# Row factors of a transformer layer spread over partitions through device memory instead of by products with diagonals

## The chip, the cores and the metric
The kernel runs on the 8 cores of one Trainium2 chip, each on its own share of the rows, with no exchange between them. The metric is the device time in microseconds (us) of the slowest core. One execution was profiled; its trace shows every instruction of TensorE (PE), VectorE (DVE), ScalarE (ACT) and GpSimd (POOL), the DMA instructions that SyncE (SP) issues, and the landing of each transfer.

## The reference
One layer on 2048 rows of 1024 columns, in float32. All of it is three parts, each closed by a norm and a sum with the row before it:

```python
h = _rmsnorm(x, norm_mix_pre[l]);  proj = h @ w_in[l]           # q, k, v, u: 512 columns each
q, k = _rope(q, cos, sin), _rope(k, cos, sin)
o_attn = _diff_attention(q, k, v, lam)                          # 4 heads, difference of two causal softmaxes
o_pool = _multiscale_pool(u, pool_w[l], pool_scale[l])          # sliding means over 2, 4, 8, 16 rows
x = x + _rmsnorm(concatenate([o_attn, o_pool]) @ w_out[l], norm_mix_post[l])
h = _rmsnorm(x, norm_cross_pre[l]);  m = _rmsnorm(mem, norm_mem[l])   # mem: 256 rows
...                                                             # attention of h on m, 4 heads
z = square(relu(h @ w_up[l])) @ w_down[l]
x = x + _rmsnorm(z, norm_mlp_post[l])
```

`_rmsnorm(x, g)` is `x * rsqrt(mean(x * x) + EPS) * g`: each row has one factor, the reciprocal of its root mean square.

## The kernel before
Each core computes the keys and values of all 2048 rows and the rest for 256 rows of its own. The program is written out by hand, instruction by instruction and engine by engine; what sets the order is each engine's own list and semaphores between them. Nothing is planned by a scheduler.

Every float32 product is made of three products of a high and a low part (`product`, L155). ScalarE makes the high part of an operand, VectorE subtracts it to make the low part.

The stages that matter here are the first ones. Keys and values are made for tiles of 128 rows: the first four together, then the own queries (`queries`), then the pool input u (`pool_input`, L1477), then tiles 4 to 15 one after the other, each with its keys (`keys(t)`), the transposes of the keys before them, score products in the gaps, and its values. The first of tile 4's keys are behind `pe.wait_ge(q_lo_done, 2)` (L1590), since they go into the bank of the transposed queries.

The weights are applied to rows of x that are not yet normalized. A row's factor (`rstd`, one column of 128 for each tile, made on GpSimd by `inverse_rms` from sums of squares of ScalarE) multiplies the result afterwards. Where rows lie on partitions, as in the rotation of keys and queries (`rotate`), the column serves as it is. In two places rows lie along the free dimension, so the factors are needed as a row that stands on all 128 partitions:

- u is computed transposed, for the core's 2 x (16 + 128) rows, the 16 being the rows ahead that the sliding means need. `own_rstd_b` (128 x 288) multiplies it (`u_scale`, L1045).
- The memory is loaded transposed into `mem_raw`, and multiplied by `mem_rstd_b` (128 x 256) and the gain before it is split into `mT_hi` and `mT_lo` (L1237 to L1254).

Both are made by a product: VectorE multiplies the identity with the column (`diagonal`, L1081), TensorE multiplies a matrix of ones with the diagonal (L1492 to L1499 and L1596 to L1603), and ScalarE copies the result out of its bank (L798, L820).

`pool_input` also holds the transposes of the rotated queries. It runs over 8 blocks k of 12 products each. `QUERY_TRANSPOSE_AFTER` (L56) says behind which blocks the transposes of the two query tiles go. ScalarE (`q_high`) and VectorE (`q_low`) split what they leave.

SyncE issues all transfers, in one list, on one hardware queue. Where it waits for a semaphore, all later transfers wait too.

Of the kernel before, what the change touches and what calls it, by code (L numbers as in the profile page):

```python
# [16 lines left out]
F32 = mybir.dt.float32  # L17
# [35 lines left out]
TOGETHER = 4  # L53
Q_AFTER = U_AFTER = TOGETHER - 1
KEY_TRANSPOSE_AFTER = {1: 0, 3: 1, 5: 2}
QUERY_TRANSPOSE_AFTER = {3: 0, 5: 1}  # L56
ROTATIONS = [("k", t) for t in range(Q_AFTER + 1)] + [("q", 0), ("q", 1)] + [("k", t) for t in range(Q_AFTER + 1, TILES)]
ROTATION = {what: n for n, what in enumerate(ROTATIONS)}

# [118 lines left out]


def build(nc, a, out):  # L180
    with ExitStack() as stack:
        def sb(name, shape, dtype=F32):
            return stack.enter_context(nc.sbuf_tensor(name, shape, dtype))

        def sem(name):
            return stack.enter_context(nc.semaphore(name))
# [44 lines left out]
        y_hi = place("y_hi", SIDE, 11776, GROUPS, TOK, dtype=F32R)  # L231
        y_lo = place("y_lo", SIDE, 12800, GROUPS, TOK, dtype=F32R)

        diag = place("diag", SIDE, 11776, 3, P)
        own_cos = place("own_cos", SIDE, 12160, 2, HD)
        own_sin = place("own_sin", SIDE, 12288, 2, HD)
        own_rstd_b = place("own_rstd_b", SIDE, 12416, OWN)
# [11 lines left out]
        pw_hi = in_keys("pw_hi", 6, BANK, GROUPS, P, dtype=F32R)  # L249
        pw_lo = in_keys("pw_lo", 7, 0, GROUPS, P, dtype=F32R)  # L250

        mem_diag = place("mem_diag", SIDE, 7680, 2, P)
        mem_rstd_b = place("mem_rstd_b", SIDE, 7936, MEM)
        o_n = place("o_n", SIDE, 8192, 2, AW)
        o_junk = place("o_junk", SIDE, 9216, VD)
# [98 lines left out]
        w_hi_done, w_lo_done = sem("w_hi_done"), sem("w_lo_done")  # L354
        ms_done, eps_done, rstd_done = sem("ms_done"), sem("eps_done"), sem("rstd_done")
        q_mm, u_mm, k_mm, v_mm = sem("q_mm"), sem("u_mm"), sem("k_mm"), sem("v_mm")
        diag_done, spread_mm, spread_copied = sem("diag_done"), sem("spread_mm"), sem("spread_copied")
        rope_step, rope_done = sem("rope_step"), sem("rope_done")
        qT_mm, q_hi_done, q_lo_done = sem("qT_mm"), sem("q_hi_done"), sem("q_lo_done")
        kT_mm, k_hi_done, k_lo_done = sem("kT_mm"), sem("k_hi_done"), sem("k_lo_done")  # L360
# [94 lines left out]
        with nc.Block() as block:  # L455

            @block.sync
            def _(sp):
# [52 lines left out]
                for t in range(TOGETHER, TILES):  # L511
                    if t > TOGETHER:
                        tile_load(t)
                    row_load(("key", t))
                    table_load(t)
                    if t == U_AFTER + 2:
                        sp.wait_ge(u_mm, 1)
                        sp.dma_start(pw_raw, a["pool_w"].rearrange("g p n -> p g n")).then_inc(pool_in, 16)
                        sp.dma_start(inv_count, a["inv_count"].partition_broadcast(P).rearrange(
                            "p (g r n) -> p g r n", g=GROUPS, n=P)).then_inc(pool_in, 16)  # L520
                        sp.dma_start(mask, a["mask"]).then_inc(mask_in, 16)
                    if ("mem", t - MEM_AFTER) in STAT:
                        row_load(("mem", t - MEM_AFTER))
# [100 lines left out]
            def _(act):  # L624
# [167 lines left out]
                for t in range(TOGETHER, TILES):  # L792
                    if t < TILES - 1:
                        x_split(t + 1)
                        row_square(("key", t + 1))
                    if t == U_AFTER + 1:
                        act.wait_ge(spread_mm, 1)
                        act.activation(own_rstd_b, ps[:, SPREAD_BANK, :OWN], ACT.Copy).then_inc(spread_copied, 1)  # L798
                        act.wait_ge(small_in, 16 * 7)
                    if TOGETHER < t < TILES - 1 and not late_keys(t - 1):  # L800
                        k_high(t - 1)
                    if t == 6:
                        act.wait_ge(lam_step, 2)
                        act.activation(lam_exp[:], lam_dot[:], ACT.Exp).then_inc(lam_exp_done, 1)
                    if t == 5:
                        act.wait_ge(pool_in, 32)
                        act.activation(pw_hi, pw_raw, ACT.Copy).then_inc(pw_hi_done, 1)
                    if t == 6:
                        act.wait_ge(pooled_step, 3)
                        act.activation(d_hi, pooled.rearrange("p g r n -> p g (r n)"), ACT.Copy).then_inc(d_hi_done, 1)  # L810
                    if t == 7:
                        act.wait_ge(y_mm, 1)
                        for g in range(GROUPS):
                            done = act.activation(y_hi[:, g], ps[:, 6 + g // 2, g % 2 * TOK:(g % 2 + 1) * TOK],
                                                  ACT.Copy, scale=pool_scale[:, g:g + 1])
                        done.then_inc(y_hi_done, 1)
                    gap(t, W_K)
                    if t == TILES - 2:
                        act.wait_ge(spread_mm, 2)
                        act.activation(mem_rstd_b, ps[:, AT_BANK, :MEM], ACT.Copy).then_inc(spread_copied, 1)  # L820
                        act.wait_ge(value_mm, A_STEPS)
                        act.activation(o_n[:, 0], ps[:, O_BANK], ACT.Copy).then_inc(o_copied, 1)
                        k_high(t)
                        k_high(t + 1)
                        value_rows_copy(t)
                        act.wait_ge(k_mm, TILES)
                        for n in range(2):
# [12 lines left out]
                    if t == TILES - 2:  # L840
                        split(0)
                        act.wait_ge(o_copied, 1)
                        for head in range(HEADS):
                            o_squares(0, head)
# [140 lines left out]
            def _(dve):  # L985
# [58 lines left out]

                def u_scale():  # L1045
                    dve.wait_ge(u_mm, 1)
                    dve.wait_ge(spread_copied, 1)
                    for g in range(GROUPS):
                        done = dve.tensor_tensor(u_a[:, g].rearrange("p r n -> p (r n)"), ps[:, U_BANK[g], :OWN],
                                                 own_rstd_b, ALU.mult)  # L1050
# [14 lines left out]
                def pool_means():  # L1065
# [11 lines left out]
                            mine = pooled[:, n:GROUPS:2, r]  # L1077
                            done = dve.tensor_tensor(mine, buffer[:, n:GROUPS:2, r, HALO:], mine, ALU.subtract)
                    done.then_inc(pooled_step, 1)

                def diagonal(target, stat, rows=P):  # L1081
                    dve.wait_ge(rstd_done, stat + 1)
                    dve.tensor_scalar(target, ident[:rows, :rows], rstd[:rows, stat:stat + 1], None, ALU.mult
                                      ).then_inc(diag_done, 1)

                def row_max(row, ns=None):

# [96 lines left out]
                dve.wait_ge(q_mm, KD)  # L1184
                for r in range(2):
                    rotate(ROTATION["q", r], Q_BANK[r], STAT["own", r], own_cos[:, r], own_sin[:, r])
                diagonal(diag[:, 0], STAT["own", 0])
                diagonal(diag[:, 1], STAT["own", 1])
                diagonal(diag[:2 * HALO, 2, :2 * HALO], STAT["own", 2], 2 * HALO)
                x_low(TOGETHER)  # L1190
                for r in range(2):
                    q_low(r)
                for t in range(TOGETHER, TILES):
# [37 lines left out]
                    gap(t, W_V)  # L1231
                    if late_keys(t - 1):
                        k_low(t - 1)
                    if t == TILES - 3:
                        for n in range(MT):
                            diagonal(mem_diag[:, n], STAT["mem", n])
                    if t == TILES - 2:  # L1237
                        dve.wait_ge(memT_in, 16)
                        dve.wait_ge(spread_copied, 2)
                        for k in range(KD):  # L1240
                            if k == 2:
                                k_low(t)
# [180 lines left out]
            def _(pe):  # L1423
# [53 lines left out]
                def pool_input():  # L1477
# [11 lines left out]
                            pe.wait_ge(rope_done, n + 1)  # L1489
                            transpose_rotated(Q_BANK[r], rotated[n % 2]).then_inc(qT_mm, 1)  # L1490
                    last.then_inc(u_mm, 1)
                    pe.wait_ge(const_done, 3)  # L1492
                    pe.wait_ge(diag_done, 3)
                    for r in range(2):
                        pe.matmul(ps[:, SPREAD_BANK, r * SPAN:r * SPAN + HALO], ones[:2 * HALO],
                                  diag[:2 * HALO, 2, r * HALO:(r + 1) * HALO], start=True, stop=True)
                        last = pe.matmul(ps[:, SPREAD_BANK, r * SPAN + HALO:(r + 1) * SPAN], ones[:], diag[:, r], start=True,
                                         stop=True)
                    last.then_inc(spread_mm, 1)  # L1499

                def transpose_rotated(bank, source):
                    for h in range(HEADS):
# [12 lines left out]
                def scores(row, ns=None):  # L1515
                    h, r, c = row
                    i = ROW[row]
                    for n in ns or range(CHUNKS[r]):
# [4 lines left out]
                        if i == ROW[0, 1, 0]:  # L1523
                            pe.wait_ge(k_lo_done, 4 * n + 4)
                        if (i, bank) == (ROW[0, 1, 0], AT_BANK):
                            pe.wait_ge(spread_copied, 2)
                        if (i, bank) == (ROW[0, 1, 0], k_bank(TILES - 1)):
                            pe.wait_ge(rope_done, len(ROTATIONS))
                        if (i, bank) == (ROW[0, 1, 1], O_BANK):
# [61 lines left out]
                for t in range(TOGETHER, TILES):  # L1591
                    if t < TILES - 1:
                        keys(t)
                    if TOGETHER < t < TILES - 1 and not late_keys(t - 1):
                        k_transpose(t - 1)
                    if t == TILES - 2:  # L1596

                        pe.wait_ge(diag_done, 3 + MT)
                        pe.wait_ge(aT_copied, A_STEPS)
                        for n in range(MT):  # L1600
                            last = pe.matmul(ps[:, AT_BANK, n * P:(n + 1) * P], ones[:], mem_diag[:, n],
                                             start=True, stop=True)
                        last.then_inc(spread_mm, 1)  # L1603
                    if t == FIRST_GAP:
                        pe.wait_ge(y_lo_done, 1)
                    gap(t, W_K)
# [345 lines left out]
```

## Time and profile before

| | |
|---|---|
| three runs | 590.01 us median (589.93 to 590.99) |
| the profiled execution | 590.48 us, of it 588.7 us span on the slowest core |
| TensorE busy | 580.5 us |
| VectorE, ScalarE, GpSimd busy | 380.1, 308.7, 35.6 us |
| hardware DMA queue | 90.60 MB, 53.0% of 16 engines' span |

The span goes from the first to the last instruction, and the time has some 1.8 us around it. Busy times are shares of the whole span; a chain of waits shows which engine the end depended on at each moment.

### The profile page before, as it was taken

How to read it: one execution, taken by the hardware profiler on the slowest of the kernel's cores; microseconds unless marked ns; L12 is line 12 of the kernel's file. 1: busy time of each engine (PE TensorE's matmuls, PEld its weight loads, DVE VectorE, ACT ScalarE, POOL GpSimd, SP SyncE). 2: the span in 40 equal slices, each digit the busy share in tenths (PEclk: the TensorE clock that was granted, in tenths of full speed). 3: DMA queues.
4: the chain of work that ended last, by engine and by line, in shares of the span. 5: the costliest groups of instructions: out<-in, count | busy, mean ns of one | idle time of the engine just before them, and what ended most of it. 6: DMA issues, size and time to landing. Idle time of an engine off the chain costs nothing.

```text
span 588.7 us, 8048 instructions; the slowest of 8 cores (587.3 to 588.7 us)
## 1 busy us (share of the span) xinstructions
PE 580.5 (99%) x3174; PEld 502.7 (85%) x3174; DVE 380.1 (65%) x554; ACT 308.7 (52%) x507; POOL 35.6 (6%) x83
## 2 busy tenths in 40 slices
PE   9999999999999999999999999999999999999995
PEld 8888988888888888899988899988888888888884
DVE  3587857645755548998756866647674755655634
ACT  5658643534555444767764754545645435335322
POOL 0113000000001000000002000000001000000001
PEclk9999999999999999999999999999999999999999
DMA  8996373333233333542388493562697676686501
GB/s 235 305 315 196 91 218 99 77 110 89 67 122 85 81 88 109 144 144 72 87 263 238 167 284 106 135 188 71 195 251 198 177 217 179 178 219 175 143 1 71
DMA packets 24725, 91.11 MB, mean 155 GB/s; under 512 B 6736, under 2 KB 7760, under 8 KB 17904
## 3 DMA queue, kind: packets, MB, share of 16 engines
q1 hardware_dynamic: 24688, 90.60, 53.0%
q8 instruction: 25, 0.41, 0.3%
q14 instruction: 12, 0.10, 0.1%
HBM read 89.54 MB, written 1.05 MB: 154 GB/s over the span
## 4 chain that ended last, share of the span: by engine, by line
PE 95%; DVE 2%; DMA 1%; ACT 1%; issue 0%; DVEq 0%; POOLq 0%; SPq 0%; POOL 0%; ACTq 0%
PE banks L157 23%; PE banks L159 23%; PE banks L158 23%; PE banks L1840 8%; PE banks L1836 5%; PE banks L1556 4%; PE banks L1546 2%; PE banks L1536 1%; PE banks L1537 1%; PE banks L1503 1%; PE banks L1834 1%; DMA keys_raw<-in_head 1%; PE banks L1689 1%; DVE attention_small L1096 0%; DVE mT_lo L1252 0%; DVE ring_lo L1257 0%
## 5 line engine op out<-in xcount | busy, mean ns | idle before, releaser
L1257 DVE TENSOR_TENSOR ring_lo<-raws,ring_hi 128x2048 fp32r<-128x2048 f32 x52 | 117.6, 2288 | 32.7 <-ACT ring_hi L756 32.5
L756 ACT ACTIVATE ring_hi<-raws 128x2048 fp32r<-128x2048 f32 x52 | 97.9, 1914 | 5.8 <-DMA raws<-in_stream 3.8
L157 PE MATMUL banks<-w_lo,x_hi 128*128 128x512 f32 x192 | 75.9, 395 | 0.0
L159 PE MATMUL banks<-w_hi,x_lo 128*128 128x512 f32 x192 | 74.9, 390 | 0.0
L158 PE MATMUL banks<-w_hi,x_hi 128*128 128x512 f32 x192 | 74.8, 390 | 0.0
L1840 PE MATMUL banks<-hT,ring_hi 128*128 128x512 f32 x210 | 53.6, 393 | 0.0
L157 PE MATMUL banks<-ring_lo,act_hi 128*128 128x512 f32 x128 | 49.8, 389 | 0.0
L158 PE MATMUL banks<-ring_hi,act_hi 128*128 128x512 f32 x128 | 49.8, 389 | 0.0
L159 PE MATMUL banks<-ring_hi,act_lo 128*128 128x512 f32 x128 | 49.8, 389 | 0.0
L1840 PEld LDWEIGHTS banks<-hT,ring_hi 128*128 128x128 f32 x210 | 37.5, 189 | 6.5
L159 PEld LDWEIGHTS banks<-w_hi,x_lo 128*128 128x128 f32 x192 | 36.0, 188 | 7.7
L158 PEld LDWEIGHTS banks<-w_hi,x_hi 128*128 128x128 f32 x192 | 36.1, 188 | 7.2
L157 PEld LDWEIGHTS banks<-w_lo,x_hi 128*128 128x128 f32 x192 | 36.1, 188 | 7.2
L968 ACT ACTIVATE relu<-banks 128x512 f32<-128x512 f32 x15 | 8.9, 597 | 60.6 <-PE banks L1840 60.6
L688 ACT ACTIVATE kst<-banks 64x512 fp32r<-64x512 f32 x32 | 18.9, 591 | 30.4 <-PE banks L1503 30.0
L1836 PEld LDWEIGHTS banks<-hT,ring_lo 128*128 128x128 f32 x240 | 32.7, 190 | 2.3
L1041 DVE TENSOR_TENSOR kst<-banks,kst 64x512 fp32r<-64x512 f32 x32 | 22.0, 689 | 17.7 <-ACT kst L688 17.2
L1836 PE MATMUL banks<-hT,ring_lo 128*128 128x256 f32 x240 | 33.5, 282 | 0.0
L1404 DVE TENSOR_TENSOR up_sum<-relu,banks 128x512 f32<-128x512 f32 x15 | 10.3, 686 | 32.9 <-ACT relu L968 32.9
L670 ACT ACTIVATE v_all<-banks,rstd 128x512 f32<-128x512 f32 x16 | 10.7, 690 | 38.8 <-PE banks L159 38.8
L158 PEld LDWEIGHTS banks<-ring_hi,act_hi 128*128 128x128 f32 x128 | 24.0, 188 | 5.0
L157 PEld LDWEIGHTS banks<-ring_lo,act_hi 128*128 128x128 f32 x128 | 24.0, 188 | 5.0
(249 smaller groups left out, 1310.3 us busy)
## 6 DMA issues: line engine op xcount, KB each, us to landing
raws<-in_stream SPq DMA_DIRECT2D x52, 1024.0 KB, 5.7
x_raw<-in_xT SPq DMA_DIRECT2D x12, 512.0 KB, 3.6
x_row<-in_x SPq DMA_DIRECT2D x12, 512.0 KB, 5.5
keys_raw<-in_head SPq DMA_DIRECT2D x8, 512.0 KB, 10.2
keys_raw<-in_w_in SPq DMA_DIRECT2D x8, 512.0 KB, 10.0
first_rows<-in_first_rows SPq DMA_DIRECT2D x4, 576.0 KB, 14.2
v_raw<-in_w_in SPq DMA_DIRECT2D x4, 512.0 KB, 15.8
own_raw<-in_own_xT SPq DMA_DIRECT2D x4, 288.0 KB, 12.0
```

The lines of the kernel that those rows point to most:

```text
L157: pe.matmul(out, w_hi, x_lo, start=start, stop=False)
L158: pe.matmul(out, w_hi, x_hi, start=False, stop=False)
L159: return pe.matmul(out, w_lo, x_hi, start=False, stop=stop)
L670: act.activation(v_all[:, t], ps[:, v_bank(t)], ACT.Copy, scale=rstd[:, stat:stat + 1]).then_inc(v_copied, 1)
L688: done = act.activation(kst[part, c:COMPS:2, t], by_block(ps[part, 2]), ACT.Copy)
L756: act.activation(ring_hi[ring_slot(j)], raws[raw_slot(j)], ACT.Copy).then_inc(ring_hi_done, 1)
L1041: done = dve.tensor_tensor(kst[other, c:COMPS:2, t], by_block(ps[part, 2]), f32(kst[part, c:COMPS:2, t]), ALU.subtract)
L1257: dve.tensor_tensor(ring_lo[ring_slot(j)], raws[raw_slot(j)], f32(ring_hi[ring_slot(j)]), ALU.subtract).then_inc(ring_lo_done, 1)
L1546: last = pe.transpose(ps[:, AT_BANK, j * P:(j + 1) * P], e0(h, r)[:, n, j * P:(j + 1) * P], ident[:])
L1556: last = pe.matmul(block_, aT(step)[:, j], v_all[:, 4 * n + j, h * VD:(h + 1) * VD], start=(n == 0 and j == 0), stop=(n == CHUNKS[r] - 1 a ...
L1836: pe.matmul(bank[:, :TOK], lo[:, k, cols], hT_hi[:, k], start=False, stop=False)
L1840: last = pe.matmul(bank, hi[:, k, cols], hT[:, k], start=False, stop=(k == KD - 1))
```

## The change
The products with diagonals, the diagonals and the copies go. Instead SyncE stores the columns of factors into a scratch row in device memory (`factor_rows`, 288 + 256 numbers), waits for the stores of the own factors (of the memory factors before it reads them), and loads the row back onto all partitions. The own factors go behind the tables of tile 4; the memory factors are stored behind the tables of tile 12, and loaded behind those of tile 14, after the score products of the core's first 128 rows, whose operand `q1` lies in the place that `mem_rstd_b` takes. `u_scale` and the scaling of the memory wait for the loads. The query transposes go behind blocks 2 and 4 of the pool input, where they went behind 3 and 5.

```diff
-QUERY_TRANSPOSE_AFTER = {3: 0, 5: 1}
+QUERY_TRANSPOSE_AFTER = {2: 0, 4: 1}
...
+    factor_rows = nc.dram_tensor("factor_rows", (OWN + MEM,), F32, kind="Internal").ap()
...
                     row_load(("key", t))
                     table_load(t)
+                    if t == TOGETHER:
+                        sp.wait_ge(rstd_done, STAT["own", 2] + 1)
+                        for r in range(2):
+                            n = STAT["own", r]
+                            sp.dma_start(factor_rows[r * SPAN + HALO:(r + 1) * SPAN].unsqueeze(1), rstd[:, n:n + 1]
+                                         ).then_inc(own_factors_out, 16)
+                            n = STAT["own", 2]
+                            sp.dma_start(factor_rows[r * SPAN:r * SPAN + HALO].unsqueeze(1),
+                                         rstd[r * HALO:(r + 1) * HALO, n:n + 1]).then_inc(own_factors_out, 16)
+                        sp.wait_ge(own_factors_out, 64)
+                        sp.dma_start(own_rstd_b, factor_rows[:OWN].partition_broadcast(P)).then_inc(own_factors_in, 16)
+                    if t == TILES - 4:
+                        sp.wait_ge(rstd_done, STAT["mem", MT - 1] + 1)
+                        for n in range(MT):
+                            stat = STAT["mem", n]
+                            sp.dma_start(factor_rows[OWN + n * P:OWN + (n + 1) * P].unsqueeze(1), rstd[:, stat:stat + 1]
+                                         ).then_inc(mem_factors_out, 16)
+                    if t == TILES - 2:
+                        sp.wait_ge(scores_mm, A_CHUNKS)
+                        sp.wait_ge(mem_factors_out, 16 * MT)
+                        sp.dma_start(mem_rstd_b, factor_rows[OWN:].partition_broadcast(P)).then_inc(mem_factors_in, 16)
...
-                        act.wait_ge(spread_mm, 1)
-                        act.activation(own_rstd_b, ps[:, SPREAD_BANK, :OWN], ACT.Copy).then_inc(spread_copied, 1)
...
-                        act.wait_ge(spread_mm, 2)
-                        act.activation(mem_rstd_b, ps[:, AT_BANK, :MEM], ACT.Copy).then_inc(spread_copied, 1)
...
-                    dve.wait_ge(spread_copied, 1)
+                    dve.wait_ge(own_factors_in, 16)
...
-                diagonal(diag[:, 0], STAT["own", 0])
-                diagonal(diag[:, 1], STAT["own", 1])
-                diagonal(diag[:2 * HALO, 2, :2 * HALO], STAT["own", 2], 2 * HALO)
...
-                        for n in range(MT):
-                            diagonal(mem_diag[:, n], STAT["mem", n])
...
-                        dve.wait_ge(spread_copied, 2)
+                        dve.wait_ge(mem_factors_in, 16)
...
-                    pe.wait_ge(diag_done, 3)
-                    for r in range(2):
-                        pe.matmul(ps[:, SPREAD_BANK, r * SPAN:r * SPAN + HALO], ones[:2 * HALO],
-                                  diag[:2 * HALO, 2, r * HALO:(r + 1) * HALO], start=True, stop=True)
-                        last = pe.matmul(ps[:, SPREAD_BANK, r * SPAN + HALO:(r + 1) * SPAN], ones[:], diag[:, r], start=True,
-                                         stop=True)
-                    last.then_inc(spread_mm, 1)
...
-                            pe.wait_ge(spread_copied, 2)
+                            pe.wait_ge(aT_copied, A_STEPS)
...
-                        pe.wait_ge(aT_copied, A_STEPS)
-                        for n in range(MT):
-                            last = pe.matmul(ps[:, AT_BANK, n * P:(n + 1) * P], ones[:], mem_diag[:, n],
-                                             start=True, stop=True)
-                        last.then_inc(spread_mm, 1)
```

On TensorE, in block 2 of the pool input (`own_hi` and `own_lo` are the core's rows, `w_hi` the weights, `rotated` a rotated query tile), a piece of the difference:

```order
 L158 MATMUL banks<-own_hi,w_hi_2_75 128x288
 L159 MATMUL banks<-own_hi,w_lo_2_107 128x288
+L1501 MATMUL banks<-ident,rotated_147 128x128 x4
 L157 MATMUL banks<-own_lo,w_hi_3_76 128x288
 L158 MATMUL banks<-own_hi,w_hi_3_76 128x288
```

The four transposes of the first query tile stand one block of 12 products sooner, and so do those of the second.

On TensorE, at the end of the pool input, ahead of the keys of tile 4 (whose first products read `w_lo_0` and `x_hi`):

```order
 L158 MATMUL banks<-own_hi,w_hi_7_80 128x288
 L159 MATMUL banks<-own_hi,w_lo_7_112 128x288
-L1495 MATMUL banks<-diag,ones 128x16
-L1497 MATMUL banks<-diag,ones 128x128
-L1495 MATMUL banks<-diag,ones 128x16
-L1497 MATMUL banks<-diag,ones 128x128
 L157 MATMUL banks<-w_lo_0_81,x_hi_138 128x512
 L158 MATMUL banks<-w_hi_0_49,x_hi_138 128x512
```

The keys now follow the last product of the pool input.

On SyncE, behind the tables of tile 4 and ahead of the load of x for tile 5 (L472), with the semaphores that an issue waits for:

```order
 L477 DMA tables<-in_rope_cos 128x64
 L478 DMA tables<-in_rope_sin 128x64
+L520 DMA factor_rows<-rstd 128x1 [waits rstd_done]
+L523 DMA factor_rows<-rstd 16x1
+L520 DMA factor_rows<-rstd 128x1
+L523 DMA factor_rows<-rstd 16x1
+L526 DMA own_rstd_b<-factor_rows 128x288 [waits own_factors_out]
 L472 DMA x_raw<-in_xT 128x1024 [waits x_lo_done]
 L483 DMA x_row<-in_x 128x1024 [waits ms_done]
```

Four stores and a load stand ahead of it, with a wait for the stores between them.

## Rows read from the trace of the kernel before

**Rows 1.** The page, parts 1 and 4: busy time of engines; the chain by engine.
```profile
PE 580.5 (99%) x3174; PEld 502.7 (85%) x3174; DVE 380.1 (65%) x554; ACT 308.7 (52%) x507; POOL 35.6 (6%) x83
...
PE 95%; DVE 2%; DMA 1%; ACT 1%; issue 0%; DVEq 0%; POOLq 0%; SPq 0%; POOL 0%; ACTq 0%
```

**Rows 2.** List of waits of TensorE, whole span: waiting line, releaser: us, times, longest.
```profile
PE banks L1574 <- POOL eps_c L570: 1.0, 1, 1.0
...
PE banks L157 <- DVE ring_lo L1257: 0.2, 1, 0.2
```

**Rows 3.** Chain, 75 to 81 us: start us, us, what.
```profile
75.62 0.44 PE banks L1503 x4
...
79.24 0.32 PE banks L1495 x2
...
80.72 0.24 PE banks L157
```

**Rows 4.** Chain, 218.5 to 223.8 us.
```profile
219.29 0.45 PE banks L1601 x4
219.74 0.23 PE banks L157
...
223.19 0.44 PE banks L1503 x4
```

**Rows 5.** Timeline of VectorE, 53 to 110 us: start us, us, what, [idle before].
```profile
68.80 0.69 DVE L1025 TENSOR_TENSOR rotated<-rotated,rope_b 128x512 f32<-128x512 f32 x1
...
70.97 0.69 DVE L1025 TENSOR_TENSOR rotated<-rotated,rope_b 128x512 f32<-128x512 f32 x1
...
78.54 1.39 DVE L1032 SCALAR_TENSOR_TENSOR q<-banks,q 64x512 fp32r<-64x512 f32 x2 [2.22 <-ACT q L680]
...
81.28 1.55 DVE L1049 TENSOR_TENSOR u_a<-banks,own_rstd_b 128x288 f32<-128x288 f32 x4
86.23 0.75 DVE L1013 SCALAR_TENSOR_TENSOR rotated<-banks,rstd,tables 128x512 f32<-128x512 f32 x1 [3.40 <-PE banks L159]
...
87.80 0.69 DVE L1025 TENSOR_TENSOR rotated<-rotated,rope_b 128x512 f32<-128x512 f32 x1
```

**Rows 6.** Timeline of ScalarE, 53 to 110 us.
```profile
76.10 2.41 ACT L680 ACTIVATE q<-banks 64x512 fp32r<-64x512 f32 x4 [1.21 <-PE banks L1503]
```

**Rows 7.** Timeline of GpSimd, 53 to 110 us.
```profile
54.67 0.54 POOL L580 TENSOR_TENSOR rstd<-mean_eps,minus_half 32x1 f32<-32x1 f32 x1
```

**Rows 8.** Timeline of SyncE's issues, 53 to 110 us.
```profile
61.16 1.41 SPq L478 DMA_DIRECT2D tables<-in_rope_sin  x1
73.42 0.33 SPq L472 DMA_DIRECT2D x_raw<-in_xT  x1
```

**Rows 9.** DMA issues: target, source, count, KB each, median us to landing.
```profile
x_raw<-in_xT SPq DMA_DIRECT2D x12, 512.0 KB, 3.6
...
own_rows<-in_halo_x SPq DMA_DIRECT2D x1, 128.0 KB, 15.6
...
gain_mix_pre<-in_norm_mix_pre SPq DMA_DIRECT2D x1, 4.0 KB, 1.8
```

**Rows 10.** Windows: us, busy of each engine (count), PE clock, DMA share, GB/s.
```profile
66.00:68.00 2.00, 2.00 (x17) 2.00 (x16) 1.63 (x4) 2.00 (x4) 0.00 (x0) 1.00 0.07 17
```

**Rows 11.** Timeline of SyncE's issues, 185 to 260 us.
```profile
192.96 0.43 SPq L478 DMA_DIRECT2D tables<-in_rope_sin  x1
```

**Rows 12.** Timeline of VectorE, 185 to 260 us.
```profile
221.19 1.39 DVE L1041 TENSOR_TENSOR kst<-banks,kst 64x512 fp32r<-64x512 f32 x2
223.08 0.88 DVE L1246 SCALAR_TENSOR_TENSOR mem_raw<-mem_raw,gain_mem,mem_rstd_b 128x256 f32<-128x256 f32 x2 [0.51 <-DMA mem_raw<-in_memT]
```

**Rows 13.** Chain, 231 to 241 us.
```profile
231.40 0.25 PE banks L159
...
240.87 0.36 PE banks L157
```

**Rows 14.** Chain, 84 to 92.5 us.
```profile
91.63 0.23 PE banks L157
```

More of the change, by code:

```diff
@@ L232, in build @@
         y_lo = place("y_lo", SIDE, 12800, GROUPS, TOK, dtype=F32R)
-        diag = place("diag", SIDE, 11776, 3, P)
         own_cos = place("own_cos", SIDE, 12160, 2, HD)
@@ L250, in build @@
         pw_lo = in_keys("pw_lo", 7, 0, GROUPS, P, dtype=F32R)
-        mem_diag = place("mem_diag", SIDE, 7680, 2, P)
         mem_rstd_b = place("mem_rstd_b", SIDE, 7936, MEM)
@@ L356, in build @@
         q_mm, u_mm, k_mm, v_mm = sem("q_mm"), sem("u_mm"), sem("k_mm"), sem("v_mm")
-        diag_done, spread_mm, spread_copied = sem("diag_done"), sem("spread_mm"), sem("spread_copied")
+        own_factors_out, own_factors_in = sem("own_factors_out"), sem("own_factors_in")
+        mem_factors_out, mem_factors_in = sem("mem_factors_out"), sem("mem_factors_in")
         rope_step, rope_done = sem("rope_step"), sem("rope_done")
@@ L1079, in pool_means @@
                     done.then_inc(pooled_step, 1)
[L1081 to L1084, printed above, removed]
                 def row_max(row, ns=None):
@@ L1233, in _ @@
                         k_low(t - 1)
-                    if t == TILES - 3:
-                        for n in range(MT):
-                            diagonal(mem_diag[:, n], STAT["mem", n])
                     if t == TILES - 2:
                         dve.wait_ge(memT_in, 16)
-                        dve.wait_ge(spread_copied, 2)
+                        dve.wait_ge(mem_factors_in, 16)
                         for k in range(KD):
@@ L1491, in pool_input @@
                     last.then_inc(u_mm, 1)
-                    pe.wait_ge(const_done, 3)
-                    pe.wait_ge(diag_done, 3)
-                    for r in range(2):
-                        pe.matmul(ps[:, SPREAD_BANK, r * SPAN:r * SPAN + HALO], ones[:2 * HALO],
-                                  diag[:2 * HALO, 2, r * HALO:(r + 1) * HALO], start=True, stop=True)
-                        last = pe.matmul(ps[:, SPREAD_BANK, r * SPAN + HALO:(r + 1) * SPAN], ones[:], diag[:, r], start=True,
-                                         stop=True)
-                    last.then_inc(spread_mm, 1)
                 def transpose_rotated(bank, source):
@@ L1595, in _ @@
                         k_transpose(t - 1)
-                    if t == TILES - 2:
-                        pe.wait_ge(diag_done, 3 + MT)
-                        pe.wait_ge(aT_copied, A_STEPS)
-                        for n in range(MT):
-                            last = pe.matmul(ps[:, AT_BANK, n * P:(n + 1) * P], ones[:], mem_diag[:, n],
-                                             start=True, stop=True)
-                        last.then_inc(spread_mm, 1)
                     if t == FIRST_GAP:
```

## The prediction
> **What bounds the kernel now.** First the page's busy times and its chain of work that ended last: TensorE (PE) is busy for 99% of the span and carries 95% of the chain [rows 1]. A share near 100% can hide waits, so next the list of waits of PE: four in the whole span, 1.7 us together, the longest at the start [rows 2]. So in the stages that the change touches, an instruction fewer on PE is time off the end, unless it uncovers a wait. What is asked of each edit is therefore whether it lies on PE, and, if it does not, which PE work hides it and for how long.
>
> Then the chain, in order of time, at the two places where products with diagonals stand. After the last product of the pool input PE goes on at 79.24 with the spread of the own factors, and the key projection of tile 4 starts at 80.72 [rows 3]. After the key transposes of tile 13 comes the spread of the memory factors at 219.29, and the key projection of tile 15 starts at 219.74 [rows 4]. In both, rows follow each other with no gap, and none of them is a wait.
>
> **What the change removes.** The own spread: four matmuls (of two passes each) between 79.24 and 80.72, that is 1.48 us [rows 3]. The memory spread: two matmuls, 0.45 us [rows 4]. Sum on PE: 1.93 us. The 1.48 is long for its work: the memory pair has two full 128x128 products in 0.45, the own group two such and two with 16 columns, which at the price of a full one would be 0.90 together. If the difference (0.58) were a change of weights that the next matmul pays anyway, the gain would be 0.90 + 0.45 = 1.35. I take 1.93, since the start of the following product is what the chain shows, and keep 1.35 for the range.
>
> Off PE go five diagonals on VectorE and two copies on ScalarE. Both engines idle around the first place (VectorE for 3.40 us before the rotation at 86.23 [rows 5], ScalarE for 1.21 us before the copy at 76.10 [rows 6]) and wait for PE there, so I put them at nothing. They cannot cost time; a gain from them is bounded by what waits there for VectorE, and PE does not wait.
>
> **The transposes that move.** PE may only start key tile 4 when the split of the transposed queries is done, since its bank holds them. VectorE ends the second split at 78.54 + 1.39 = 79.93 [rows 5]. Now PE comes there at 80.72 and does not wait. Without the spread it would come at 79.24 and wait 0.7 us. The move prevents that: one step of the pool input is (79.24 - 76.06) / 2 = 1.59 us [rows 3], so the second transposes start three steps and 0.44 before 79.24, at 74.03, and the first at 74.03 - 3.18 - 0.44 = 70.41. Both find their source: the first rotation ends at 68.80 + 0.69 = 69.49, the second at 70.97 + 0.69 = 71.66 [rows 5]. Then ScalarE copies for 2.41 us [rows 6] from 74.47 + 0.05 to 76.93 (the first tile's copy, from 70.9, is out of its way by 73.3), and VectorE's split of 1.39 ends at about 78.4. PE arrives at 79.24: 0.8 us to spare. On PE itself the move costs nothing, the same eight transposes between the same products.
>
> **What the change adds.** Own factors: SyncE (SP) waits for the factors, the last of which GpSimd ends at 54.67 + 0.54 [rows 7], and issues four stores of single columns behind the tables of tile 4, at 61.16 + 1.41 = 62.57 [rows 8]. At 0.33 to 1.41 us an issue [rows 8] the last is out between 63.9 and 68.2. No row shows a store of 4-byte pieces, so their landing is bounded: below by the smallest load in as many pieces, 1.8 us; above by the slowest small load, 15.6 us, in the crowded beginning [rows 9]. That is between 65.7 and 83.8. The place is nearer to the first: the DMA engines are busy for only 0.07 of the stretch from 66 to 68 [rows 10]. I take the late issue with the short landing, 70.0, and 3.6 us (a load of over three times the bytes [rows 9]) for the broadcast back: own_rstd_b stands at about 74. It is wanted when the pool input is through, at 79.24. Behind the waiting SP stands the load of x for tile 5, which went at 73.42 [rows 8]; stores that land at 70 don't hold it.
>
> Memory factors: two stores two tiles ahead, and a broadcast behind the tables of tile 14, which SP issues at 192.96 [rows 11]. It waits for the stores and for score products that PE has ahead of tile 13. mem_rstd_b is wanted at 223.08 [rows 12], some 30 us later, nearly twice the slowest landing of 15.6 [rows 9]: nothing, unless that cover shrinks to half.
>
> **Where it could stall next.** With the memory spread gone PE reaches the key transposes of tile 14 0.45 us sooner, at 222.74 in the old clock, not 223.19 [rows 4]. They need the split of tile 13's keys out of the same bank, which ends at 221.19 + 1.39 = 222.58 [rows 12]. That holds with 0.1 us to spare, so at most a tenth is lost. Then comes the stretch in which the chain leaves PE for VectorE: from 231.65 (the end of the product at 231.40) over the splits of memory to 240.87, with 0.2 us of wait on PE [rows 2, 13]. It starts from the end of a PE product, so it begins 1.93 us sooner as a whole.
>
> **Sum.** The profiled execution took 590.48 us, span 588.7 and 1.8 around it: 590.48 - 1.93 = 588.55. The median of the three runs is 0.47 lower, 590.01, so on that scale **588.1 us**, 0.33% less. About 0.2%, or 1.2 us, is what a measurement of this kernel can tell from no change.
>
> **The rivals.**
> *The query split still ends last.* If the transposes or copies come later than worked out, PE waits up to the 0.7 us that it would have waited without the move: 588.8. Against it stand 0.8 us to spare; for it, that this path runs over three engines. Chance 0.07.
> *The gain is given back in the memory stretch.* Between 223 and 240 ScalarE and VectorE alternate, and VectorE waits 0.51 us at 223.08 for the load of the memory rows [rows 12]. If that load did not come sooner with the rest, VectorE would run late by up to 1.93 and PE with it: 588.1 to 590.0, no change. Against it: the load is issued when tile 15's split lets it, which follows PE's key transposes of tile 12 and loses the memory diagonals ahead of it. Chance 0.13.
> *Slower: SP is stuck behind the stores.* Tile 5's keys start on PE at 91.63 [rows 14], at 90.15 after the change, and need the rotation of tile 4 (86.23 to 88.49, 2.26 us), ahead of it the scaling of u (1.55) [rows 5], and ahead of that the split of x of tile 5 (a copy and a subtraction, at most the 2.41 + 1.39 of a query tile [rows 5, 6]), whose load takes 3.6 [rows 9]: the load must go at 90.15 - 2.26 - 1.55 - 3.80 - 3.6 = 78.9, and the stores must have landed at about 78.5, 8 us after I expect them. From there PE is late by as much. At the upper end, 83.8, that is 5.3 us: 593.4, slower by 0.6%. For it speaks only the crowded beginning, against it the empty queue. Chance 0.08. The Trainium skill states the rule behind it (DMA: Bandwidth & Descriptors, sections Anatomy of one DMA and Specifications), for transfers that GpSimd issues: most of the fixed 2 us is the wait for the receipt of its last byte, which "can cause a surprisingly long delay especially when the write target is HBM", and pieces under 512 bytes are read, changed and written back. No run here shows such a store yet.
>
> **How the numbers follow.** The forecast has 0.72; 588.1, or up to 588.7 if the own spread is worth only 0.90. Half of the first rival and the forecast are faster by over 0.2% (under 588.8): 0.76. The other half, the second rival and a small delay by the third are within: 0.17. Slower: 0.07. The range goes from 587.2 (the three runs lie 1.06 apart, and I allow most of that below) to 589.8, which takes in the first rival and much of the second; outside are the third, the end of the second and some below: under 0.2. The forecast's own range is 587.2 to 588.8.
>
> **What would show it.** In the new profile: key tile 4 starts right behind the last pool input product, near 79.2, with no wait on PE; the query splits end near 78.4; tile 5's x goes out near 73; u is scaled soon after 79.5; key tile 15 follows the transposes of tile 13 directly; from there all of PE stands 1.9 us earlier up to the end. The prediction is wrong if PE shows a wait at key tile 4, at key tile 5 (the stores) or between 223 and 241, or if the first matmul behind a removed group takes the 0.58 back.

## The result, and the profile after

The changed kernel took 604.64 us in the median, the kernel before 590.12 beside it: ratio 1.0238, interval 1.0224 to 1.0252. It is slower by 14.5 us, where 588.1 had been forecast. The profiled execution took 605.11 us, with a span of 603.3 on the slowest core, core 5; the other cores' spans are 592.5 to 598.7. One run of this kernel, and all but one of the experiment with the memory factors alone, were disturbed by a lower clock on some of the cores and are left out; the others of this kernel lie between 603.42 and 605.11 us (with it the median would be 604.88).

The page of core 5, which answers [rows 1]:

```profile
PE 584.0 (97%) x3162; PEld 504.4 (84%) x3162; DVE 379.0 (63%) x549; ACT 308.5 (51%) x505; POOL 32.9 (5%) x83
...
PE 84%; DMA 7%; DVE 4%; ACT 2%; SPq 1%; issue 1%; DVEq 0%; POOLq 0%; POOL 0%; ACTq 0%
```

Twelve instructions fewer on PE, and yet 3.5 us more of busy time; and PE's share of the chain fell from 95 to 84%, with 7% on DMA. The list of waits of PE, which answers [rows 2] (waiting line, releaser: us, times, longest):

```profile
PE banks L157 <- DVE rotated L1042: 5.9, 1, 5.9
PE banks L1554 <- ACT keys_tail L717: 4.4, 1, 4.4
PE banks L1544 <- DVE keys_tail L1133: 1.3, 1, 1.3
PE banks L1572 <- POOL eps_c L591: 1.0, 1, 1.0
```

The fourth was there before. The first three, 11.6 us, are new. The engines named there are only the last link. What they waited for is seen in the chain that ended last, 60 to 100 us (start, us, what):

```profile
65.38 16.52 DMA factor_rows<-rstd
...
82.28 7.76 DMA x_raw<-in_xT
...
92.05 1.55 DVE u_a L1066 x4
...
95.08 0.70 DVE rotated L1042
...
95.83 0.79 PE banks L157
```

The last column store went out at 65.38 and was confirmed 16.5 us later; forecast had been a landing at 70.0. Read on from there: the load of x for tile 5 leaves at 82.28, not at 73.42 [rows 8], its split and the scaling of u follow, then the rotation, and PE, done with tile 4 at 89.9, starts the keys of tile 5 at 95.83.

The second place is in the part of the memory factors. The issues of SyncE:

```profile
179.75 0.33 SPq L483 DMA_DIRECT2D x_row<-in_x  x1
...
181.07 0.90 SPq L531 DMA_DIRECT2D factor_rows<-rstd  x2
182.01 0.44 SPq L472 DMA_DIRECT2D x_raw<-in_xT  x1
```

ScalarE, a little later:

```profile
191.10 1.06 ACT L667 ACTIVATE x_row<-x_row 128x1024 f32<-128x1024 f32 x1 [10.33 <-DMA x_row<-in_x]
...
192.16 1.18 ACT L709 ACTIVATE kst<-banks 64x512 fp32r<-64x512 f32 x2
```

A row load that was issued 1.3 us ahead of the two stores lands 11.3 us after its issue. ScalarE stands still for it, and behind it, on its list, stands the copy of the transposed keys on which PE depends: hence the 4.4 and 1.3 us. Nobody wanted the memory factors yet. That it was the stores that held this load is argued here from the times alone; a load issued right behind such stores is measured below.

The third part of the loss is no wait. Windows around the first stop of PE (us, PE busy, PEld, DVE, ACT, POOL, granted clock, DMA share, GB/s):

```profile
84.00:92.00 8.00, 5.92 (x27) 4.56 (x25) 1.27 (x2) 1.80 (x3) 0.00 (x0) 1.00 0.99 213
92.00:96.00 4.00, 0.17 (x1) 0.17 (x2) 3.93 (x10) 1.19 (x3) 0.74 (x2) 0.82 0.92 363
96.00:100.00 4.00, 4.00 (x10) 3.13 (x11) 3.86 (x6) 2.30 (x4) 0.62 (x2) 0.50 0.35 127
100.00:104.00 4.00, 4.00 (x16) 3.15 (x15) 1.26 (x3) 0.00 (x0) 0.47 (x1) 0.83 0.23 61
104.00:108.00 4.00, 4.00 (x21) 3.36 (x20) 3.68 (x7) 1.81 (x3) 0.00 (x0) 1.00 0.54 211
```

After PE stood still from 89.9 to 95.8 the granted clock falls to 0.50, the level of 1.2 GHz, and 10 matmuls pass in 4 us, where 21 do at 2.4 GHz. Behind the second stop the same is seen:

```profile
194.00:198.00 4.00, 2.71 (x11) 2.42 (x12) 2.62 (x6) 1.87 (x5) 0.00 (x0) 0.50 0.44 38
198.00:202.00 4.00, 4.00 (x16) 3.24 (x15) 1.67 (x5) 1.39 (x4) 0.00 (x0) 0.71 0.38 125
```

The account of core 5 closes to about a microsecond: the waits give 11.6; busy time should have fallen by 1.93 from 580.5 to 578.6, and is 584.0, so the lower clock added some 5.4 us; 11.6 + 5.4 - 1.93 = 15.1, against a span that grew by 603.3 - 588.7 = 14.6. It can't be had closer, since the 580.5 is that of core 2, and PE's busy time before was 579.3 to 580.6 us over the eight cores.

### The profile page after: what moved, and what is told of

Same layout as the page of the kernel before. It is cut to its first block, busy times and chain, and to the rows that moved or that the text cites. A ratio compares the mean times of both kernels' runs of the same rounds, so it can differ in the third digit from the quotient of the medians.

```text
span 603.3 us, 8024 instructions; the slowest of 8 cores (592.5 to 603.3 us)
## 1 busy us (share of the span) xinstructions
PE 584.0 (97%) x3162; PEld 504.4 (84%) x3162; DVE 379.0 (63%) x549; ACT 308.5 (51%) x505; POOL 32.9 (5%) x83
## 4 chain that ended last, share of the span: by engine, by line
PE 84%; DMA 7%; DVE 4%; ACT 2%; SPq 1%; issue 1%; DVEq 0%; POOLq 0%; POOL 0%; ACTq 0%
PE banks L157 20%; PE banks L159 20%; PE banks L158 20%; PE banks L1830 8%; PE banks L1826 5%; PE banks L1554 3%; DMA factor_rows<-rstd 3%; PE banks L1544 2%; DMA x_row<-in_x 2%; PE banks L1535 1%; PE banks L1534 1%; DMA x_raw<-in_xT 1%; PE banks L1824 1%; PE banks L1501 1%; DMA keys_raw<-in_head 1%
## 5 line engine op out<-in xcount | busy, mean ns | idle before, releaser
L157 PE MATMUL banks<-w_lo,x_hi 128*128 128x512 f32 x192 | 77.3, 402 | 5.9 <-DVE rotated L1042 5.9
L157 PEld LDWEIGHTS banks<-w_lo,x_hi 128*128 128x128 f32 x192 | 36.9, 192 | 13.7 <-DVE rotated L1042 6.3
L1018 DVE TENSOR_TENSOR x_lo<-x_raw,x_hi 128x512 fp32r<-128x512 f32 x24 | 15.5, 688 | 26.7 <-ACT x_hi L685 26.7
L159 PEld LDWEIGHTS banks<-ring_hi,act_lo 128*128 128x128 f32 x128 | 24.0, 188 | 5.0
```

The lines of the kernel that those rows point to most:

```text
L157: pe.matmul(out, w_hi, x_lo, start=start, stop=False)
L159: return pe.matmul(out, w_lo, x_hi, start=False, stop=stop)
L1018: dve.tensor_tensor(x_lo[t % 2][:, ks], x_raw[:, ks], f32(x_hi[t % 2][:, ks]), ALU.subtract).then_inc(x_lo_done, 1)
```

## The experiments

**The halves apart.** The first kernel has the own factors through memory and the transposes moved, with the memory factors by products as before; the second the memory factors only; the third moves the transposes only.

> Of the change only the own factors go through device memory (with the moved query transposes); the memory factors are spread by products as before. If the wait of SyncE for the stores and the late load of tile 5 are the first half of the loss, TensorE waits 2 to 6 us before the keys of tile 5 and no longer around 185 to 200 us, and the time is 594 to 599 us. A rival that puts the loss on the memory factors says 588.5 us.

> Of the change only the memory factors go through device memory; own factors and query transposes are as before. If the two stores hold up the load of x ahead of or behind them, TensorE waits 3 to 6 us in the score gaps of tiles 12 and 13, and the time is 593 to 597 us. If only the wait of SyncE for the own factors costs, the time is 589.5 us, before less 0.45.

> Of the change only the query transposes are moved one block earlier; all factors are spread by products as before. The move should cost and gain nothing, 590.0 us, since TensorE arrives at the keys of tile 4 behind the own spread anyway. If the move is what stalls, this run is slower by several us.

| | us | ratio to before |
|---|---|---|
| own factors and transposes | 597.53 (595.75 to 597.8) | 1.0106, 1.0064 to 1.0147 |
| memory factors | 596.16 (one run) | |
| transposes | 590.34 | 0.9997, 0.9983 to 1.0011 |

The halves cost 7.4 and 6.0 us (the second from a single run), 13.4 of the 14.5 (their slowest cores differ), and the moved transposes by themselves nothing. Both times lie where they were expected. The wait of PE with the own factors alone, and then the chain with the memory factors alone:

```profile
PE banks L157 <- DVE rotated L1035: 6.2, 1, 6.2
```

```profile
174.59 18.39 DMA x_raw<-in_xT
```

That load of 512 KB went out right behind the two stores and took 18.39 us, where the median before was 3.6 [rows 9]. SyncE did not wait for these stores there: it went on and issued. So stores do harm to the transfers beside them, not only to SyncE when it waits for them.

**Is it SyncE's wait, or the stores?** The wait and the load of the factors were put behind the loads of tile 5 (own factors only):

```diff
-                        sp.wait_ge(own_factors_out, 64)
-                        sp.dma_start(own_rstd_b, ...)
...
+                    if t == TOGETHER + 1:
+                        sp.wait_ge(own_factors_out, 64)
+                        sp.dma_start(own_rstd_b, ...)
```

> As own_only (597.5 us), but SyncE waits for the stores and issues the spread back only after the loads of tile 5, not before them. If the loss comes only from SyncE standing still, tile 5's x lands in time, the factors some 5 us after the stores, and the time is 590 to 593 us. If the stores also hold what is queued behind them, as the trickle of packets behind two stores in store_shapes suggests, the load of tile 5 takes over 6 us and lands hardly sooner than the stores, and the time is 593 to 597 us.

Measured 596.22 us, ratio 1.0104 (1.0091 to 1.0117); with the wait in front it was 1.0106. The issue of x of tile 5, and who waited for what (core 1):

```profile
72.09 0.34 SPq L473 DMA_DIRECT2D x_raw<-in_xT  x1
```

```profile
ACT x_hi L677 <- DMA x_raw<-in_xT: 15.3, 2, 8.7
```

```profile
DVE u_a L1060 <- DMA own_rstd_b<-factor_rows: 4.6, 1, 4.6
```

x of tile 5 leaves at 72.09, sooner than before (73.42), and still ScalarE waits up to 8.7 us for it: the load is held though SyncE doesn't stand still. But PE doesn't wait for x last here. The chain that ended last runs over the factors:

```profile
62.83 15.49 DMA factor_rows<-rstd
...
78.34 12.99 DMA own_rstd_b<-factor_rows
```

The stores are confirmed after 15.49 us, the spread back takes another 12.99, and VectorE, with x of tile 5 split by then, waits 4.6 us more before it can scale u. On all eight cores u waited for the factors, for 3.4 to 5.5 us. So taking the wait away doesn't help, but the run doesn't show what the held load of x alone would have cost, since the spread went out later too. That stores nobody waits for cost time is shown by the memory factors alone.

**How slow is which store?** The kernel before, with trials behind its last output, one store at a time and each waited for:

```diff
+                def trial(n, dst, src):
+                    sp.dma_start(dst, src, allow_slow_non_contiguous=True).then_inc(trial_done, 16)
+                    sp.wait_ge(trial_done, 16 * (n + 1))
+                col = rstd[:, 0:1]
+                trial(0, packed0[:].unsqueeze(1), col)
+                trial(1, packed1[:].unsqueeze(1), col)
+                trial(2, apart64[:, 0:1], col)
...
+                trial(12, load_alone, a["x"][:P, :])
```

> The kernel before, with a row of transfers added behind the last store of the result, one after the other, each waited for by SyncE: stores of one column as 128 pieces of 4 bytes packed into 512 bytes of device memory (three times); the same pieces 64 and 512 bytes apart; 16 pieces of 4 bytes; 128 pieces of 32, 64 and 512 bytes; one piece of 512 bytes; the 128 pieces into one partition on the chip; a spread of 512 bytes to 128 partitions; a load of 512 KB alone, and the same load ahead of and behind two packed stores. What it computes is unchanged; only the landing times count. Theory A (4-byte stores that share a few lines of device memory are confirmed one after the other): packed stores land after some 10 to 14 us, as the 14.0 us in the changed kernel; 64 and 512 bytes apart they land after 2 to 3 us, 16 pieces after 2 to 3 us, 512-byte pieces and the single piece after about 2 us, the store into a partition on the chip after about 2 us. Rival B (any store of 4-byte pieces into device memory is slow, wherever the pieces lie): the spaced ones take 10 us or more too, the on-chip one 2 us. Rival C (the number of pieces is what costs): everything with 128 pieces takes 10 us or more, on the chip too, the 16 pieces and the single one 2 us. Rival D (the stores are quick by themselves, and were slow behind other traffic): all land within 3 us here. The load of 512 KB takes 3 to 5 us alone; if stores hold up the queue, more than 8 us with them.

The issues of core 4 and of core 5, its neighbour, for the second packed store, the stores 64 bytes apart and the load by itself:

```profile
601.33 0.33 SPq L582 DMA_DIRECT2D packed<-rstd  x1
615.01 1.72 SPq L582 DMA_DIRECT2D apart<-rstd  x2
...
643.60 0.33 SPq L582 DMA_DIRECT2D load_alone<-in_x  x1
647.90 0.33 SPq L600 DMA_DIRECT2D load_ahead<-in_x  x1
```

```profile
600.84 0.33 SPq L582 DMA_DIRECT2D packed<-rstd  x1
607.10 0.32 SPq L582 DMA_DIRECT2D apart<-rstd  x1
615.09 0.32 SPq L582 DMA_DIRECT2D apart<-rstd  x1
...
634.89 0.33 SPq L582 DMA_DIRECT2D load_alone<-in_x  x1
647.25 0.33 SPq L600 DMA_DIRECT2D load_ahead<-in_x  x1
```

From an issue to the next is a store with its wait. On core 4 128 packed pieces of 4 bytes took 13.68 us, and the two stores 64 and 512 bytes apart 1.40 each; adjacent pieces of 32 bytes 1.41, one piece of 512 bytes 1.08, a column into one partition on the chip 1.99. That is what the theory of a price by the piece wanted: (13.7 - 1.4) / 128 = 0.1 us each, and it rules out that every store to device memory, or every small piece, is slow. Sixteen packed pieces, for which it wanted 2 to 3 us, took 1.33 to 2.40 over the eight cores. The load of 512 KB behind two packed stores, with another load ahead of them, kept SyncE waiting for 15.2 to 18.3 us (18.3 on core 4), as expected far over the 8; by itself it took 3.4 to 4.0 of waiting on the four cores where it was quick.

The other cores correct the size. Core 5's second packed store was through in 6.26 us, and its store 64 bytes apart, which is quick on core 4, took 7.99: it ended at 615.09, when core 4's packed store did (615.01). Its load took 12.36 against 4.30, and core 4 was in a packed store until 643.60. (Each core's times count from its own first instruction. That those of neighbours can be laid side by side is read from such ends: in the four pairs the held quick store and the neighbour's packed one end within 0.2 us of each other.) In each of the four pairs of neighbours (0 and 1, 2 and 3, 4 and 5, 6 and 7) one core's load took 10.39 to 12.36 us while the other was storing, the other's 3.79 to 4.30. Over eight cores and three stores, 128 packed pieces took 6.26 to 7.46 us ten times and 11.24 to 13.95 fourteen times. So a packed store holds back the transfers of its neighbour too, and two at once look as if they shared their time: the 13.68 is what core 4's store took beside core 5's. Nearest to a store by itself is core 7's second, 7.13 us, beside which core 6 issued only the two spaced ones. The Trainium skill has a basis for it (HBM Reference, opening line and section Specifications (TRN2)): device memory is "Shared between NeuronCore pairs". The trace agrees that neighbours share something on the way to it; here it isn't bandwidth, since the DMA engines of core 4 moved 0 GB/s while its first packed store was open, and those of core 5 as little. Windows of core 4 (us, length, granted clock, DMA share, GB/s):

```profile
587.00:589.00 2.00, 0.50 0.04 0
589.00:595.00 6.00, 0.50 0.00 0
595.00:601.00 6.00, 0.50 0.00 0
```

The packets were all out by 589; the confirmation came at 601.3.

**What makes a store quick?** The same again with other numbers and distances of pieces.

> The kernel before with trials at the very end of its program, when all else is done: each store is issued by SP alone and waited for before the next. What is asked is which property of the column store makes it take 13.1 to 13.9 us, when 128 pieces of 4 bytes that lie 64 bytes apart take 1.40 us and 128 adjacent pieces of 32 bytes 1.41 us (both from the first such kernel). Theory A: the price goes by the pieces that share a unit of memory of 32 to 64 bytes, each piece of such a unit waiting for the one before it, anywhere in the run, so the time is about 1.4 us plus 0.1 us a piece: 128 packed pieces 13 to 14 us, 64 about 7.5, 32 about 4.5; pieces of 4 bytes 8 and 16 bytes apart still near 13, 32 bytes apart either 13 (unit of 64) or 1.4 (unit of 32); adjacent pieces of 8 and 16 bytes near 13 and those of 32 bytes 1.4. Rival B: the price goes with the span of memory that pieces share, 512 bytes for a whole packed store: then 8 bytes apart (a span of 1024 bytes) costs the same a piece, but 16 and 32 bytes apart, and adjacent pieces of 8 or 16 bytes, fall in steps, about to half each, rather than at one place: near 13, 7, 4, 1.4. Rival C: only pieces of 4 bytes that touch each other are slow: then everything but the packed ones takes 1.4 us. The packed column read back, 128 pieces of 4 bytes as a load, is without a forecast by A, B or C; if reading is slow too, 13 us, else about 2 us.

| trial | issue to next issue, us, 8 cores |
|---|---|
| 128 packed pieces of 4 bytes | 7.78 to 14.63 |
| 64 packed | 6.62 to 7.84 on six cores, 14.09 and 14.76 on two |
| 32 packed | 3.02 to 3.55 on six, 5.17 and 5.47 on two |
| 128 pieces of 4 bytes, 8 bytes apart | 4.96 to 7.37 |
| 16 bytes apart | 2.21 to 3.00 |
| 32 bytes apart | 1.40 to 1.44 on four, 1.79 to 3.50 on the four whose neighbour stored slowly then |
| adjacent pieces of 8 bytes | 3.75 to 6.06 |
| adjacent pieces of 16 bytes | 1.39 to 1.44 |
| adjacent pieces of 32 bytes | 1.40 to 1.44 on four, 3.50 to 4.00 on four likewise |

No theory comes through whole. A price by the piece, as it was put, fails: pieces 16 bytes apart took 2.21 to 3.00 us and adjacent pieces of 16 bytes 1.4, where it wanted near 13 for both. Whether 64 packed pieces cost half of 128 can't be read, since the neighbour was always storing too (on core 3 6.97 us after 7.80, with core 2 in a packed store of 14.41 meanwhile). That only touching 4-byte pieces are slow fails at 8 bytes apart. The steps of about a half with the distance (from 7 by 5 and 2.4 to 1.4) are those of the rival that goes by a shared span; but 16 adjacent bytes at once are quick, which it did not say. What serves as a rule: adjacent pieces of 16 bytes, or pieces of 4 bytes 32 bytes apart, were quick. Why packed ones are not stays open, as the trace doesn't show what a transfer does after its packets; nor was one core tried with its neighbour silent.

**The repair.** The columns are first laid as rows of one partition on the chip (into `ones`, no longer used), and the rows go to device memory as whole pieces (those of the memory factors a tile later than the columns went). One kernel has the transposes moved, one has them where they were:

```diff
+                        for n, rows in ((0, P), (1, P), (2, 2 * HALO)):
+                            sp.dma_start(ones[n:n + 1, :rows], rstd[:rows, stat:stat + 1], ...).then_inc(own_row, 16)
+                        sp.wait_ge(own_row, 48)
...
-                            sp.dma_start(factor_rows[r * SPAN + HALO:(r + 1) * SPAN].unsqueeze(1), rstd[:, n:n + 1]
+                            sp.dma_start(factor_rows[r * SPAN + HALO:(r + 1) * SPAN].unsqueeze(0), ones[r:r + 1, :]
```

> The changed kernel with one hop more: the columns of factors go first, in pieces of 4 bytes, into rows of single partitions on the chip (in ones, unused by then); from there each goes to device memory as one piece of 64 or 512 bytes, and is spread back as in the change. If only the form of the stores was wrong (theory A), the hops take about 2.0, 1.1 and 3 us as in the quiet of store_shapes, SyncE is free before 73 us, TensorE waits nowhere, and the time is what was forecast for the change, 588.1 us (587.6 to 588.7). If passing factors through device memory costs for another reason (a wait of SyncE for any round trip, or a clock that falls without the products), it stays above 592 us.

> As via_row, but the query transposes stay behind blocks 3 and 5 of the pool input as before the change. If the prediction's step on them holds, TensorE now waits 0.7 us for the second split of the queries before the keys of tile 4: 588.8 us, 0.7 above via_row. If the move is worth nothing, both are the same.

| | us | ratio to before |
|---|---|---|
| rows on the chip first | 588.44 | 0.9975, 0.9961 to 0.9988 |
| the same, transposes in the old place | 589.32 | 0.9985, 0.9976 to 0.9994 |

The first is faster than both kernels, though by only 0.25% against the kernel before. Its page and SyncE's issues (core 1):

```profile
PE 578.6 (99%) x3162; PEld 501.0 (85%) x3162; DVE 379.1 (65%) x549; ACT 308.7 (53%) x505; POOL 32.7 (6%) x83
```

```profile
66.30 1.81 SPq L521 DMA_DIRECT2D ones<-rstd  x3
...
72.49 0.34 SPq L527 DMA_DIRECT2D factor_rows<-ones  x1
73.69 0.35 SPq L530 DMA_DIRECT2D own_rstd_b<-factor_rows  x1
74.09 0.43 SPq L473 DMA_DIRECT2D x_raw<-in_xT  x1
```

The rows are confirmed 1.2 us after the last of their stores went out (72.49 to 73.69), where the columns took 16.5 on core 5. SyncE is free at 73.69, somewhat later than the 73 that were expected. PE's busy time is 577.6 to 578.8 us over the eight cores, some 1.7 less than before, and the new waits of PE are gone on all of them. So the loss came from the form of the stores, and not from the way through device memory as such. With the transposes in the old place one wait stands in PE's list:

```profile
PE banks L157 <- DVE q L1058: 0.7, 1, 0.7
```

## Why the prediction was wrong, point by point

**The own stores' landing: the step that failed.** The prediction bounded it between 65.7 and 83.8 and took 70.0, "since the place is nearer" to the quiet one: it went by how busy the DMA engines were. They were idle indeed (0 GB/s on core 5 from 72 to 82 us), and the stores took 16.5 us. The row chosen, a small load, says nothing of how a store is confirmed. On core 5 it ended at 81.91; over the eight cores it took 9.9 to 16.5 us, in each pair of neighbours one core 9.9 to 11.8 and the other 14.5 to 16.5. The upper end of the bound, 83.8, was nearly right; its chance was not.

**The third rival named the mechanism and its path,** SyncE behind the stores, then the load, the split, u, the rotation and key tile 5, with a point of decision at 78.5. It gave 0.08, and at most 593.4. Measured on that path: from the issue of the load to PE 95.83 - 82.28 = 13.55 us, against 3.6 + 3.80 + 1.55 + 2.26 = 11.21; the load took 7.76 instead of 3.6. What it left out is that the stores hold the loads beside them, so SyncE needn't wait for there to be a loss: with the memory factors alone it didn't, and 6.0 us were lost. The neighbour's stores seem to do so too. Core 4's were confirmed at 75.16 in the same profile, in time for the 78.5 of the rival, and its x left at once:

```profile
75.16 0.32 SPq L526 DMA_DIRECT2D own_rstd_b<-factor_rows  x1
75.53 0.43 SPq L472 DMA_DIRECT2D x_raw<-in_xT  x1
```

```profile
88.69 1.15 ACT L685 ACTIVATE x_hi<-x_raw 128x512 fp32r<-128x512 f32 x2 [12.05 <-DMA x_raw<-in_xT]
```

It arrived at 88.69, 13.2 us on. Core 5's stores were open until 81.9, and core 4's transfers picked up only then (us, length, granted clock, DMA share, GB/s):

```profile
76.00:82.00 6.00, 1.00 0.64 11
82.00:86.00 4.00, 1.00 0.83 92
86.00:89.00 3.00, 1.00 0.90 297
```

The quote from the Trainium skill (DMA: Bandwidth & Descriptors, section Anatomy of one DMA), a surprisingly long delay of the receipt when the target is device memory, stood beside that rival; the trace agrees, though the Trainium skill says it of transfers that GpSimd issues and these are SyncE's: for core 4's first packed store in the trials the packets were out within 1.6 us and the confirmation came after 13.9.

**The memory factors at "nothing": failed.** The 30 us of cover were there and the factors were not late. The cost came from the stores' effect on loads of x for other tiles, which the step didn't look at: 6.0 us alone, in one run.

**No term for the clock: missing.** A wait was taken to cost its length. On core 5 11.6 us of waits, in two places, drew some 5.4 us more at the granted clock of 0.50 and on its way back. With one stop each it was some 2.6 (own factors alone: 6.2 us of waiting, 581.6 busy where 580.5 - 1.48 was due) and 3.2 (memory factors alone: 3.6 us of waiting, 583.2 busy where 580.5 - 0.45 was due). Each of these is good to about a microsecond; a price by the stop fits them better than one by its length, and more isn't shown.

**What PE loses: right.** In the repaired kernel the key products follow the pool input at once, and the first of them takes the same 0.23 us as the next ones, so the whole 1.48 of the own spread was won and no 0.58 came back (chain of core 1):

```profile
78.70 0.13 PE banks L159
78.83 0.23 PE banks L157
79.06 0.23 PE banks L158
```

Its 588.44 us lies 0.3 above the 588.1 forecast for this change.

**The moved transposes: right.** On core 5 the second split ends at 76.72 + 1.39 = 78.11, forecast 78.4:

```profile
76.72 1.39 DVE L1049 SCALAR_TENSOR_TENSOR q<-banks,q 64x512 fp32r<-64x512 f32 x2 [2.22 <-issue]
```

In the old place they cost PE the 0.7 us worked out, and 0.9 in the time of the repaired kernel. On cores 0 and 6 of the changed kernel the split was late all the same, by 3.6 and 4.5 us of waiting, since ScalarE stood 7.9 and 8.8 us at a held load of x ahead of the copies: the stores again, and not the move.

**The memory stretch** of the second rival, 223 to 241 us, gave nothing back in the repaired kernel, whose waits of PE are those of before less one of 0.2.

## What to carry to other kernels

Ask of a new transfer not only when its own data is wanted, but what else is in flight beside it, on the neighbour core too: two stores of 512 bytes cost 6 us in a place where nobody waited for them. Store a column by way of a row on the chip; pieces of 16 bytes and more were quick in the trials, but not tried in the kernel. And price a stop of PE at its length and some 3 us behind it, which is what stops of 3.6 to 6.2 us drew here.

## What the runs showed of the hardware

- 128 pieces of 4 bytes, packed in device memory, were confirmed after 6.3 to 14.6 us; the same pieces 32 bytes apart after 1.4 where the neighbour held nothing up, and the packed column read back took 1.9 to 2.2.
- While one such store was open and nothing else issued, the DMA engines moved 0 GB/s for 12 us, and loads beside such stores are slow: SyncE waited 4.0 us for 512 KB by itself and 18.3 behind two such stores, both on core 4.
- The delay goes over to the neighbour core, as far as times of two cores can be compared: in all four pairs a store of 1.4 us took 7 to 8 there, and a load of 4 us 10 to 12.
